# Moving 64 tokens between cores, a shorter dispatch, and rotary queries made by VectorE: one change to an eight-core encoder layer

### What is the reference?

```python
h = rms_norm(x)                                   # x: (2, 4096, 2048)
c_q, c_kv, k_pe, z_mla, q_swa, k_swa, v_swa, z_swa, q_mem, z_mem = split(h @ w_in)
# A: 8 heads, low-rank q and kv, a rotary part of 64 per head, causal over 64-frame chunks
q = rms_norm(c_q) @ w_uq;  q_nope, q_pe = q[..., :128], rope(q[..., 128:])
k_nope, v = split(rms_norm(c_kv) @ w_ukv);  k_pe = rope(k_pe)
y_mla = softmax((q_nope k_nope + q_pe k_pe) * scale, mask) @ v * silu(z_mla)
# B: 8 heads of 64 over a window of two chunks, with sinks; C: 4 heads over 256 memory tokens
y = concat(y_mla, y_swa * silu(z_swa), y_mem * silu(z_mem)) @ w_out
return rms_norm(x + y)

def apply_rope(x, cos, sin):                      # half = 32
    x1, x2 = x[..., :half], x[..., half:]
    return concat([x1 * cos - x2 * sin, x2 * cos + x1 * sin])
```

### What was edited?

Role 0 gets 1408 tokens and role 1 1024, both whole numbers of 128-token tiles. The role is one number instead of two, and the branch ladder asks for 3, 2, 1 in that order. The rotary queries are no longer copied out of PSUM by ScalarE and swapped between partitions by four DMAs: VectorE multiplies them straight out of PSUM, once by the cosine and in four pieces of 32 partitions by the sine, whose output stands 32 partitions apart from its input, and subtracts. The first four weight chunks have buffers of their own beside the ring of five, some weight loads are issued at other places, and the loads of the output weights wait for TensorE to have come to the point where the plan issues them. The planner gets other start times (`PARTED`), one other tuning number for role 3, and another random search for SBUF places. A helper `halves` is added that nothing calls.

```diff
-ROLES = ((0, 1344), (1344, 1088), (2432, 896), (3328, 768))
+ROLES = ((0, 1408), (1408, 1024), (2432, 896), (3328, 768))
...
-BEGIN, PARTED, LATE, MB_US, SWAP = 9.0, (12.0, 19.0, 24.0, 26.0), .2, 2.95, 6.0
+BEGIN, PARTED, LATE, MB_US, SWAP = 9.0, (8.0, 12.0, 12.0, 12.0), .2, 2.95, 6.0
-TUNE = ((10, 6, 1.2, 3, 7, 6, 1.0), (8, 0, 1.2, 3, 8, 6, 1.0), (10, 0, 2.6, 4, 5, 6, 1.0), (8, 2, 2.6, 4, 6, 6, 0.6))
+TUNE = ((10, 6, 1.2, 3, 7, 6, 1.0), (8, 0, 1.2, 3, 8, 6, 1.0), (10, 0, 2.6, 4, 5, 6, 1.0), (8, 2, 2.6, 4, 7, 6, 0.6))
...
+    def wn(self, j):
+        if j < 4:
+            return "wq_%d" % j, None
+        return self.ring("w", j - 4), j - SLOTS["w"] if j - 4 >= SLOTS["w"] else None
...
-            self.fetch_w(end)
+            if kind != "cq":
+                self.fetch_w(end)
...
-        for _ in range(SLOTS["w"] - 4):
-            self.fetch_w(0)
+        self.fetch_w(0)
         if no > 2:
             self.load_own(2, 0)
+            for _ in range(SLOTS["w"] - 1):
+                self.fetch_w(0)
...
+        while self.fetched < 4 + SLOTS["w"]:
+            self.fetch_w(self.now - 14)
...
-        t = self.put("act", t, ("qu", p, u), on_scalar(T), [a])
-        self.give(b, 1, t, ("act", ("qu", p, u)))
-        t = self.load("sp", t, ("qv", p, u), "qv%d" % (j % 2), [a, v], 4)
-        t = self.put("dve", max(t, self.end["csq",]), ("qp", p, u), 3 * on_vector(T), [a, v, "csq", "Qp%d" % p], 3)
+        t = self.put("dve", max(t, self.end["csq",]), ("qp", p, u), 6 * on_vector(T), [a, v, "csq", "Qp%d" % p], 6)
+        self.give(b, 1, t, ("dve", ("qp", p, u)))
...
-            w.wait_ge(*landed["qv", p, u])
-            tt(a, a, cs[:, 0, o:o + T], mult).then_inc(S["dve"], 1)
-            tt(v, v, cs[:, 1, o:o + T], mult).then_inc(S["dve"], 1)
+            w.wait_ge("pe", tick["pe"][op])
+            if j >= 2:
+                w.wait_ge("dve", tick["dve"][("qp",) + R.qp_at[j - 2]])
+            tt(a, M.ps(b, 0, T), cs[:, 0, o:o + T], mult).then_inc(S["dve"], 1)
+            for g in range(4):
+                i0 = 32 * (g ^ 1)
+                tt(v[32 * g:32 * g + 32], M.ps(b, 0, T, i0, i0 + 32), cs[i0:i0 + 32, 1, o:o + T], mult).then_inc(S["dve"], 1)
             w.wait_ge("dve", tick["dve"][op] - 1)
-            tt(M.t["Qp%d" % p][:, o:o + T], a, v, add).then_inc(S["dve"], 1)
+            tt(M.t["Qp%d" % p][:, o:o + T], a, v, ALU.subtract).then_inc(S["dve"], 1)
...
+            w.wait_ge("pe", R.passed("pe", R.wo_at[i]))
...
-        hi, lo = e.alloc_register("hi_" + name), e.alloc_register("lo_" + name)
-        e.reg_load(hi, role_d[0:1, 0:1])
-        e.reg_load(lo, role_d[0:1, 1:2])
-        with e.If_eq(hi, 0):
-            with e.If_eq(lo, 0):
-                program(0)
+        role = e.alloc_register("role_" + name)
+        e.reg_load(role, role_d[0:1, 0:1])
+        with e.If_ne(role, 3):
+            with e.If_ne(role, 2):
+                with e.If_ne(role, 1):
+                    program(0)
+                with e.Else():
+                    program(1)
             with e.Else():
-                program(1)
+                program(2)
         with e.Else():
-            with e.If_eq(lo, 0):
-                program(2)
-            with e.Else():
-                program(3)
+            program(3)
```

More of the change, by code:

```diff
@@ L453, in fetch_w @@
         if j < 36:
-            n = self.buf(self.ring("w", j), [128, 16, 128], BF16)
-            self.load("pool", key, ("w", j), "w%d" % (j % SLOTS["w"]), [n], 1, 1.0)
+            n = self.buf(self.wn(j)[0], [128, 16, 128], BF16)
+            self.load("pool", key, ("w", j), n, [n], 1, 1.0)
             self.fetched += 1
@@ L476, in proj @@
         b = self.take(1, job)
-        t = self.pe(job, 16 * columns(T), ["x%d" % u, self.ring("w", j)], self.end["w", j])
+        t = self.pe(job, 16 * columns(T), ["x%d" % u, self.wn(j)[0]], self.end["w", j])
         end = self.now
@@ L538, in mem_kv @@
         b = self.take(1, job)
-        t = self.pe(job, 16 * columns(256), ["xm", self.ring("w", j)], max(self.end["w", j], self.end["r", "m"] - 1.5))
+        t = self.pe(job, 16 * columns(256), ["xm", self.wn(j)[0]], max(self.end["w", j], self.end["r", "m"] - 1.5))
         self.chunk_end[j] = job
@@ L888, in phase2 @@
         self.taken, self.acc_at, self.p2_left, self.p2_end = {}, [], [], {}
-        self.ends, self.ready = {}, {}
+        self.ends, self.ready, self.wo_at = {}, {}, {}
         self.ob, self.nacc, self.accs, self.accb = {}, 0, {}, {}
@@ L1119, in load_out @@
         self.buf("wo%d" % i, [128, 16, 512], BF16)
+        self.wo_at[i] = self.now
         self.load("pool", self.now, ("wo", i), "wo%d" % i, ["wo%d" % i], 1, 4.0)
@@ L1226, in place @@
         rnd = np.random.RandomState(3)
[L1227 to L1231, removed]
+        best, good = None, None
+        for trial in range(500):
+            if trial < 10:
+                c = (1, 5, 20, 60, 200)[trial % 5] * 2.0
+                g = {n: nbytes[n] ** (1 + trial // 5) * (span[n][1] - span[n][0] + c) for n in mine}
+            else:
+                g = {n: good[n] * (rnd.uniform(.4, 2.5) if rnd.uniform() < .1 else 1.0) for n in mine}
             at = dict(here)
@@ L1245, in place @@
             if best is None or key < best[0]:
-                best = (key, at, before, top)
+                best, good = (key, at, before, top), g
         _, self.at, before, self.top = best
@@ L1317, in mm, with halves @@
         return e.matmul(out, lhsT=l, rhs=r, start=s0, stop=s1, skip_group_check=True)
+    def halves(one, other):
+        for (o, l, r, s0, s1), (o2, l2, r2, t0, t1) in zip(one, other):
+            mm(o, l[0:64], r[0:64], s0, False)
+            mm(o2, l2[64:128], r2[64:128], t0, False)
+            mm(o2, l2[0:64], r2[0:64], False, t1)
+            i = mm(o, l[64:128], r[64:128], False, s1)
+        return i
     for op in R.order["pe"]:
@@ L1399, in tensor @@
             T, q = R.TQ[u], R.qo[u]
-            wt = M.t[R.ring("w", j)]
+            wt = M.t[R.wn(j)[0]]
             w.wait_ge(*landed["w", j])
@@ L1731, in scalar @@
             e.activation(out=out, in_=src, func=AF.Copy).then_inc(S["act"], 1)
[L1732 to L1739, removed]
         elif k == "exp":
@@ L2037, in vector @@
             T, o, j = R.TQ[u], R.O0[u], R.qps[p, u]
-            a, v, cs = M.t["qu_%d" % (j % 2)][:, 0:T], M.t["qv_%d" % (j % 2)][:, 0:T], M.t["csq"]
+            a, v, cs, b = M.t["qu_%d" % (j % 2)][:, 0:T], M.t["qv_%d" % (j % 2)][:, 0:T], M.t["csq"], R.bank[op][0]
             w.wait_ge(*landed["csq",])
-            w.wait_ge(*landed["qv", p, u])
-            tt(a, a, cs[:, 0, o:o + T], mult).then_inc(S["dve"], 1)
-            tt(v, v, cs[:, 1, o:o + T], mult).then_inc(S["dve"], 1)
+            w.wait_ge("pe", tick["pe"][op])
[5 more added lines that the diff above has]
+                tt(v[32 * g:32 * g + 32], M.ps(b, 0, T, i0, i0 + 32), cs[i0:i0 + 32, 1, o:o + T], mult).then_inc(S["dve"], 1)
             w.wait_ge("dve", tick["dve"][op] - 1)
-            tt(M.t["Qp%d" % p][:, o:o + T], a, v, add).then_inc(S["dve"], 1)
+            tt(M.t["Qp%d" % p][:, o:o + T], a, v, ALU.subtract).then_inc(S["dve"], 1)
         elif k == "mask":
@@ L2157, in gpsimd @@
             src = dr["wmk"][c + SRC[kind]] if kind in ("mk", "mv") else dr["wti"][SRC[kind] + c]
[L2158 to L2161, removed]
+            n, last = R.wn(j)
+            if last is not None:
+                w.wait_ge("pe", tick["pe"][R.chunk_end[last]])
+            e.dma_start(out=M.t[n][:, :, :].rearrange("p a b -> p (a b)"), in_=src).then_inc(S[n], 16)
         elif k == "x":
@@ L2252, in sync @@
                         in_=dr["csq"][0:256 * R.NT].rearrange("(p c) -> p c", c=2 * R.NT)).then_inc(S["csq"], 16)
[L2253 to L2260, removed]
         elif k == "xo":
@@ L2322, in build @@
     }
-    role_d = din("role", [1, 2], I32)
+    role_d = din("role", [1, 1], I32)
     dr["out"] = nc.dram_tensor("out", [128 * NMAX, D], F32, kind="ExternalOutput").ap()
@@ L2493, in _prepare @@
             "wkv": wkv, "wti": wti, "wmk": wmk, "wuq": wuq, "wukv": wukv, "wo": wo, "gv": gvv, "gfin": gfin,
-            "swab": swab, "sinkr": sinkr, "hm": hm, "sel": sel, "role": np.array([[role // 2, role % 2]], np.int32),
+            "swab": swab, "sinkr": sinkr, "hm": hm, "sel": sel, "role": np.array([[role]], np.int32),
         })
```

### Where does the old version spend its time?

How to read it: one execution, slowest core, us unless ns; L and a number is a source line. 1 busy time by engine, 2 the same in 40 slices (tenths; PEclk the granted TensorE clock), 3 DMA queues, 4 the chain that set the end, 5 groups by cost and what they waited for, 6 DMA issues and landing times.

```text
span 740.5 us, 12747 instructions; the slowest of 8 cores (694.2 to 740.5 us)
## 1 busy us (share of the span) xinstructions
PE 668.1 (90%) x4409; PEld 375.8 (51%) x4409; DVE 422.9 (57%) x746; ACT 406.6 (55%) x650; POOL 52.9 (7%) x93
## 2 busy tenths in 40 slices
PE   0899989888992989999999999999999899999993
PEld 0356767533461756666665455455455364444441
DVE  1449744556565634455566777766777684334343
ACT  2245243457454425777667887888778772222221
POOL 3301221100000211011000000000001000000000
PEclk9999999999996999999999999999999999999997
DMA  8995089743156676376101000001007994442442
GB/s 193 218 248 170 11 175 174 129 89 58 29 129 119 106 128 113 59 180 130 35 1 27 5 1 24 9 1 25 9 1 135 201 201 148 175 168 85 171 133 70
DMA packets 21296, 75.60 MB, mean 102 GB/s; under 512 B 3864, under 2 KB 7128, under 8 KB 18528
## 3 DMA queue, kind: packets, MB, share of 16 engines
q0 software_dynamic: 10304, 46.96, 33.6%
q1 hardware_dynamic: 10912, 27.65, 11.3%
HBM read 100.05 MB, written 8.91 MB: 147 GB/s over the span
## 4 chain that ended last, share of the span: by engine, by line
PE 79%; DMA 6%; ACT 4%; DVE 4%; issue 4%; DVEq 1%; SPq 0%; ACTq 0%
PE psd L1317 79%; DMA xms_r<-xm 2%; DMA w_r<-wti 1%; DMA xr_r<-xu 1%; ACT pmb_r L1748 1%; DMA w_r<-wmk 1%; ACT rim_r L1609 1%; ACT rim_r L1757 1%; DVEq L2339 1%; DVE acc_r L1798 1%; DVE xm_r L1944 0%; SPq L2260 0%; DVE psd L1998 0%; DVE qt_r L1798 0%; DVE p_r L1798 0%
## 5 line engine op out<-in xcount | busy, mean ns | idle before, releaser
L1317 PE MATMUL psd<-x_r,w_r 128*128 128x448 bf16 (+2 forms) x1344 | 220.9, 320 | 7.3 <-DVE qm_r L1798 3.7
L1317 PEld LDWEIGHTS psd<-x_r,w_r 128*128 128x128 bf16 x1344 | 130.9, 99 | 86.2 <-issue 16.0
L1748 ACT ACTIVATE pmb_r<-psd 128x768 bf16<-128x768 f32 (+3 forms) x156 | 129.3, 877 | 21.0 <-PE psd L1317 19.8
L1317 PE MATMUL psd<-Qn_r,K_r 128*128 128x256 bf16 (+3 forms) x400 | 82.5, 306 | 4.2 <-DVE K_r L2034 1.9
L1767 ACT ACTIVATE junk_r<-xo_r 128x512 f32<-128x512 f32 x34 | 21.4, 629 | 90.0 <-DVE xo_r L1798 87.1
L1317 PE MATMUL psd<-pmb_r,V_r 128*128 128x256 bf16 (+3 forms) x400 | 69.0, 304 | 0.5 <-ACT pmb_r L1748 0.4
L1317 PE MATMUL psd<-wo_r,gA_r 128*128 128x512 bf16 (+1 forms) x288 | 64.3, 379 | 0.0
L1317 PE MATMUL psd<-x_r,wkv_r 128*128 128x512 bf16 (+2 forms) x192 | 36.1, 351 | 21.7 <-DVE x_r L1807 19.6
L1798 DVE TENSOR_TENSOR xo_r<-psd,xo_r 128x512 f32<-128x512 f32 x34 | 23.4, 689 | 48.9 <-PE psd L1317 48.8
L1317 PEld LDWEIGHTS psd<-Qn_r,K_r 128*128 128x128 bf16 x400 | 31.9, 97 | 36.4 <-issue 28.3
L1798 DVE TENSOR_TENSOR p_r<-pmb_r,pmb_r 128x896 bf16<-128x896 bf16 (+2 forms) x64 | 38.2, 608 | 19.1 <-ACT pmb_r L1748 19.0
(11 more groups left out here) (163 smaller groups left out, 924.1 us busy)
## 6 DMA issues: line engine op xcount, KB each, us to landing
w_r<-wti POOLq DMA_DIRECT2D x28, 512.0 KB, 10.4
wo_r<-wo POOLq DMA_DIRECT2D x4, 2048.0 KB, 37.8
xo_r<-xo SPq DMA_DIRECT2D x8, 1024.0 KB, 5.0
out<-xo_r SPq DMA_DIRECT2D x14, 512.0 KB, 2.7
xs_r<-xu POOLq DMA_DIRECT2D x4, 1024.0 KB, 15.6
xr_r<-xu POOLq DMA_DIRECT2D x4, 1024.0 KB, 10.5
w_r<-wmk POOLq DMA_DIRECT2D x8, 512.0 KB, 6.7
xs_r<-xu POOLq DMA_DIRECT2D x4, 768.0 KB, 32.8
```

What stands on the lines that cost most here:

```text
L1317: return e.matmul(out, lhsT=l, rhs=r, start=s0, stop=s1, skip_group_check=True)
L1748: e.activation(out=M.t[R.ring("pmb", n)][:, :, 0:c], in_=M.two(R.bank["front", n][0], c), func=AF.Exp, scale=MLA_SCALE).then_inc(S["act"], 1)
```

### How fast was the old version?

| | core 0 (role 0) | core 1 (role 3) | core 2 (role 1) | core 3 (role 2) |
|---|---|---|---|---|
| tokens | 1344 | 768 | 1088 | 896 |
| PE busy, us | 633.49 | 658.08 | 668.06 | 656.29 |
| VectorE busy, us | 380.69 | 426.77 | 422.95 | 415.63 |
| ScalarE busy, us | 334.44 | 441.62 | 406.61 | 418.84 |
| PE busy from 0 to 30 us | 12.02 | 1.01 | 8.28 | 9.34 |
| PE busy from 30 to 110 us | 78.26 | 77.08 | 77.17 | 79.48 |
| PE busy from 110 to 330 us | 214.41 | 195.05 | 194.40 | 205.84 |
| PE busy from 330 to 640 us | 292.37 | 304.63 | 299.35 | 300.45 |

### Did it help?

New time over old: 1.0112, so slower.

The changed kernel takes 744.87 us in the median of four executions, the kernel before 736.63 (737.86 over all four); the ratio is 1.0112, with a 95% interval from 1.0064 to 1.0159. The changed kernel is slower by about 1%, and the core that ends last is another one.

A forecast was written before the change was run, and what follows sets the result against it. The slowest core sets the time, with TensorE busy about nine tenths: role 0's 694.2 us plus 28 for tokens gives about 722, role 3's 728.9 less 8 gives 721; about 1 us lies between span and time. Predicted 722 us, between 711 and 732.

The forecast's parts named there:

- the tokens: Moving 64 tokens from role 1 to role 0: 28 us, role 1 falling to about 712 us, role 0 rising to about 722.
- core 1's start: Role 3's start: of two issue-only stretches, 6.73 and 7.82 us, one goes; 8 us counted, role 3 ending at 721.
- the shorter dispatch: Role 3's branches: one stretch of issue and one of two reads of the role go, counted as 8 us.
- the rotary change: Likeliest off the path: removes a copy and DMA swap, adds 20 us to a VectorE busy under 60% of the span.
- The forecast's own way to the slower side: VectorE operations precede key copies and sums TensorE awaits; all 20 us show on role 0, ending at 743; slower 0.06.

### Why was the prediction wrong?

**The cause.** The kernel became 1.1% slower because core 0, which got the 64 tokens, grew by 48.1 us and, with core 4 of the same role, became the slowest by 30. The main cause is the rotary queries made by VectorE: with them alone set back the kernel took 724.0 us, 1.9% less than before and 20.9 less than the changed kernel, and core 0's span was 22.6 us shorter. 13.0 of these stand in the attention stage and 9.2 in the output stage, where TensorE had waited for output weights; those loads still waited for TensorE, but now came in time. The other 25.5 us are close to the 28 us that the tokens were forecast to cost.

**Right: the tokens.** The forecast gave the 64 tokens 28 us on core 0 and took as much from core 2. With the rotary queries set back core 0's parts are 14.7 us up to the attention, 3.5 in it and 7.3 in the output stage, 25.5 together. Core 2 fell to 708.2 us where 712 was forecast. With the old tokens and all else changed core 0 took 710.5 us and core 2 741.4, so beside the new rotary queries the tokens cost core 0 31.8 us.

**Undersized, without effect: core 1's start.** The forecast gave the shorter dispatch 8 us, for one of two stretches in which VectorE waited for nothing but issue. GpSimd's first work behind the branches comes 8.0 us sooner, but VectorE's comes 12.9 us sooner, behind a load and no longer behind issue, the first matmul 16.4, and the core ends 21.2 us sooner. No run set the dispatch back alone, so its share is not shown; the tokens alone, with the old branches, already shortened core 1 by 9.7 us, which is not explained. None of it shows in the time, since core 0 ends 30 us later.

**The step that failed.** The forecast put the rotary change off the path, because it adds 20 us to a VectorE that is busy for less than 60% of the span. That is a mean over stages with different limits. In core 0's attention stage, where most of this work falls (18.0 us more for VectorE, so the amount was about right), VectorE was already busy for 103.9 of 137.8 us and TensorE for 121.0. There the change made the stage 13.0 us longer, and the term that the forecast put at nothing cost core 0 22.6 us in all. The forecast's own way to the slower side, 743 us with the VectorE work in front of what TensorE waits for, named this mechanism. That its time comes so close to 744.87 us is partly luck: it put all 20 us on VectorE, where 13.0 showed, and late weight loads, which it did not have, made up the rest.

**How the added work reaches TensorE.** It does so on two ways, and closing one opens the other. Of the 13.0 us of the attention stage, about 8 are TensorE standing still and about 5 its matmuls running at a lower mean clock (0.97 of full speed against 1.00). With the planner counting six operations, TensorE waits for ScalarE's copies of scores (8.5 us, 1.6 with the old rotary queries); the likely reason, argued from the planner's code, is that a rotary query then holds its bank of PSUM, the memory that TensorE writes to, for longer. With three operations but that plan the stage was still 152.0 us, and no shorter on core 4, which runs the same program; with the bank freed by a copy it was 149.8. With the planner counting three and VectorE making six, the waits for copies fell to 2.0 us, but TensorE waited 5.9 us for the rotary queries and 6.1 for VectorE's products of outputs, and the stage was 158.0 us. With the bank freed as well, it waited 13.6 us for these products, and the stage was 156.7 us; with the same count and three operations behind a swap it was 141.3. So where the plan makes no room, 18.1 us of VectorE's work lengthen the stage by 15.4, and where it does, the room costs TensorE about as much. How the 13.0 us divide among operations, bank and order is not settled: the parts overlap and don't add.

**Not priced: the new wait of the weight loads.** The diff showed it and the forecast passed it over. Three of four loads went out at 535 us and later, the last landed after 43.7 us, TensorE stood still for 6.8 us and then worked at about half clock, another 2.7 us. Without that wait the kernel took 736.15 us, 8.7 less. It has a use where rotary queries are swapped by DMA: with the swaps put back and no wait, a load in flight made a swap of 2.0 us take 11.7, and the kernel took 738.2 us instead of 724.0.

### What carries over to other kernels?

Read an engine's slack in the stage where the new work will stand, not over the span: here 75% busy in the stage stood behind 55% over core 0's span (380.69 of 694.2 us). Splitting a VectorE operation over partitions multiplies its time (687 ns for 32 partitions, 679 for 128, of the same 512 columns), so a swap by four pieces costs four operations; that it saves a copy and a DMA on engines with room paid nothing here. When work moves from one core to another, the receiver can be the new slowest, as here, and every other part of the change is to be priced on the receiver.

### What did the runs show of the hardware that was not expected?

A short swap by DMA (64 KB, 2.0 us) took 11.2 to 11.7 us in two kernels when a 2 MB weight load from another engine's queue was issued just before it. A stop of 6.8 us on TensorE cost 9.5 us, as the clock granted behind it was 0.54 over 5.9 us. In the attention stage the clock fell without so long a stop: it was 0.50 for 5 us behind 5 us in which TensorE was busy for 3.12, and over the stage the same matmuls took 130.35 us at a mean of 0.97 and 125.40 at 1.00. A float32 product of VectorE over 32 partitions took as long as one over 128.
